# Latent attention's queries made two tiles ahead, and weight reads placed after the first attention's last scores

## What was changed

In `mla`: `window` now places the product, the square, the sum and the scaling of the tile two ahead (`tiles`, which also run from the first half into the second) in pairs 0 to 3, the norm and rotation of the next tile in pairs 0 and 1, and the transposes in pair 3 as before. `keys(0)` makes the queries of tile 0 and begins those of tile 1; between the halves no queries are made. In `gqa`: the reads of `wil`'s other columns and of `wig` become a step of their own, `fetch3`, after the last scores; parts of the last output product and the first latent product take other places around the last three pairs.

```diff
@@ -2958,6 +2958,8 @@
                 yield ("keys_end",)
             yield from slot
         todo, place = [], 0
+        first, second = ([("lat",) + x for x in m.order(i)] for i in range(2))
+        products = out_slots(NTT - 1)
         for g in range(-1, G + 1):
             if g + 1 < G:
                 n, p, _ = st.pairs[g + 1]
@@ -2965,13 +2967,20 @@
                     starts = list(itertools.accumulate((places(x) for x in range(g, g + 8)), initial=0))
                     todo, place = dealt(window(n), starts[-1] if n + 1 < NTT else 26, starts), 0
                 yield ("score", g + 1)
-            if g == G:
-                yield from gate_turns(NTT - 1)[0]
-                yield ("gTe", NTT - 1, 0)
             if g > 0:
                 yield ("weigh", g - 1)
                 if (g - 1) % 4 == 3:
                     yield ("consume", st.pairs[g - 1][0], (g - 1) // 4 % 2, g - 1)
+            if g == G - 2:
+                for slot in products[:4]:
+                    yield from slot
+            elif g == G - 1:
+                yield ("scores_end", g)
+                yield ("lat", "fetch3")
+                yield from first
+                for slot in products[9:13]:
+                    yield from slot
+                yield gate_turns(NTT - 1)[0][0]
             if g < G:
                 for u in range(places(g)):
                     if g >= 0 and u == 0 and not st.by_transfer(g):
@@ -2979,6 +2988,10 @@
                     if place < len(todo):
                         yield from todo[place]
                     place += 1
+                    if g == G - 3 and u == 3:
+                        yield gate_turns(NTT - 1)[0][1]
+                    elif g == G - 3 and u == 4:
+                        yield ("gTe", NTT - 1, 0)
                     if g + 1 < G and u == exp_at(g, 0):
                         yield ("exp", g + 1, 0)
                     if g + 1 < G and u == exp_at(g, 1):
@@ -2993,24 +3006,19 @@
                     if g + 1 < G and st.by_transfer(g + 1) and u == places(g) - 1:
                         yield ("move_a", g + 1)
         yield ("attention_end", G - 1)
-        first, second = ([("lat",) + x for x in m.order(i)] for i in range(2))
-        products = out_slots(NTT - 1)
-        yield ("gT", NTT - 1, 1)
-        yield from first[:1]
-        yield ("gTe", NTT - 1, 1)
-        for slot in products[:8]:
+        yield from (("gT", NTT - 1, 1), second[0], ("gTe", NTT - 1, 1))
+        for slot in products[4:9]:
             yield from slot
-        yield from first[1:]
-        yield from products[8]
-        yield from second
-        for slot in products[9:]:
+        yield from second[1:]
+        for slot in products[13:]:
             yield from slot
 
+    late_banks = {("gT", NTT - 1, 1): 4, ("o", NTT - 1, 1): 2}
     turns_of_banks, around, own = {False: itertools.cycle((4, 5)), True: itertools.cycle((5, 6))}, [False], {}
 
     def claim(*what):
 
-        own[what] = next(turns_of_banks[around[0]])
+        own[what] = late_banks[what] if what in late_banks else next(turns_of_banks[around[0]])
         return own[what]
 
     def pe_product(kind, n, lhs, w, half, kk, ready):
@@ -3054,10 +3062,11 @@
                 m.t["dead"], m.feed.junk_free = t["mm"], t["q", NTT - 1]
                 m.feed.x_free, m.feed.h_free = feed.x_free, [t["mm"], t["qb"]]
             ahead[0](*x)
+        elif kind == "scores_end":
+            for b in range(5):
+                free[b] = st.t["exp", x[0], 1]
         elif kind == "attention_end":
             around[0] = False
-            for b in range(5):
-                free[b] = st.t["exp", x[0], 1]
             free[7] = st.free7
             m.feed.junk, m.feed.junk_free, m.feed.banks, m.feed.own_banks[2] = m.junk, st.weighed.at, (4, 5), (4, 3)
         elif kind == "keys_end":
@@ -3574,6 +3583,7 @@
             sp.e.dma_start(rope, a["c_rope"].rearrange("(n p) c -> p n c", p=P)[:, :, 128:192]).then_inc(*row_in.up(16))
         elif kind == "fetch2":
             sp.e.dma_start(m.wil[:, :, 0:288], wv[:, :, 0:288]).then_inc(*kv_in.up(16))
+        elif kind == "fetch3":
             sp.e.dma_start(m.wil[:, :, 288:672], wv[:, :, 288:672]).then_inc(*q_in.up(16))
             sp.e.dma_start(m.wig, wv[:, :, 672:1696]).then_inc(*g_in.up(16))
         elif kind == "weights2":
@@ -3619,6 +3629,7 @@
     dve.e.tensor_scalar(qn, qn, -96 ** -0.5, None, ALU.mult).then_inc(*normed.up())
     t_qn = normed.at
     t["OT"] = FREE
+    t["queries read"] = [t["qk"]]
 
     def key_source(c):
         return k.ps[:, 1024 * (c % 2):1024 * (c % 2) + 1024].rearrange("p (h d) -> p h d", h=8)
@@ -3626,7 +3637,7 @@
     def key_square(c):
         return Pb[1][:, 512 * (c % 2):512 * (c % 2) + 512].rearrange("p (h d) -> p h d", h=8)
 
-    def queries(hh, n):
+    def begun(hh, n):
         for part in range(2):
             for kk in range(3):
                 yield ("mmq", hh, n, part, kk)
@@ -3639,12 +3650,21 @@
         yield from rest(2)
         yield ("qscale", n)
         yield None
+
+    tiles = [(hh, n) for hh in range(2) for n in range(NT)]
+
+    def queries(hh, n):
+        yield from begun(hh, n)
         yield ("qnorm", n)
         yield None
         yield ("qplain", hh, n)
         yield from rest(2)
         yield ("qadd", hh, n)
         yield None
+        yield from (("qturn", hh, n, 0), ("qTe", hh, n, 0))
+        yield None
+        yield from (("qturn", hh, n, 1), ("qTe", hh, n, 1))
+        yield None
 
     def last_gate(hh):
         yield ("gT", hh, NT - 1)
@@ -3653,7 +3673,7 @@
         yield None
 
     def keys(hh):
-        bg = itertools.chain(() if hh else queries(hh, 0), last_gate(0) if hh else ())
+        bg = last_gate(0) if hh else itertools.chain(queries(0, 0), begun(0, 1))
         for c in range(NTT):
             if not hh or c > 1:
                 yield ("key", hh, c)
@@ -3670,15 +3690,13 @@
                 yield from slots(bg)
         yield ("wk", 1) if hh == 0 else ("wo",)
         yield from (s for s in bg if s)
-        yield from (("qturn", hh, 0, 0), ("qTe", hh, 0, 0))
         yield ("kturn", hh, NTT - 2)
-        yield from (("qturn", hh, 0, 1), ("qTe", hh, 0, 1))
         yield ("kscale", hh, NTT - 1)
         yield ("kTe", hh, NTT - 2)
         yield from (("kturn", hh, NTT - 1), ("kTe", hh, NTT - 1), ("keys_all",))
 
-    def query_bank(n, part):
-        return 5 + part if n else 5
+    def query_bank(hh, n, part):
+        return 5 if hh == 0 and n < 2 else 5 + part
 
     def pe_program(kind, *x):
         if kind == "latturn":
@@ -3713,7 +3731,7 @@
             lo, hi = ((0, 512), (512, 768))[part]
             pe.wait_ge(*t["wq", hh])
             pe.wait_ge(*t["qa"])
-            b = query_bank(n, part)
+            b = query_bank(hh, n, part)
             pe.wait_ge(*free[b])
             ins = pe.e.matmul(k.bank(b)[:, 0:hi - lo], qaT[:, kk, P * n:P * n + P], wqb[:, kk, lo:hi], start=kk == 0, stop=kk == 2)
             if kk == 2:
@@ -3822,8 +3840,9 @@
             hh, n, part = x
             lo, hi = ((0, 512), (512, 768))[part]
             act.wait_ge(*t["mmq"])
-            act.wait_ge(*t["qk"])
-            b = query_bank(n, part)
+            for tok in t["queries read"]:
+                act.wait_ge(*tok)
+            b = query_bank(hh, n, part)
             act.e.activation(qk[:, lo:hi], k.bank(b)[:, 0:hi - lo], ACT.Copy).then_inc(*evac_a.up())
             t["qe"] = free[b] = evac_a.at
         elif kind == "consume":
@@ -3833,12 +3852,12 @@
             act.e.activation(OT, k.bank(7).rearrange("p (j t) -> p j t", j=4), ACT.Copy).then_inc(*evac_a.up())
             t["st"].free7 = t["O", n] = evac_a.at
 
-    def scores_read(n):
-        return tuple(t["st"].t["scored", 4 * n - 1, x] for x in ("A1", "B2")) if n else (t["qT free"],)
+    def scores_read(hh, n):
+        return tuple(t["st"].t["scored", (4 * n - 1) % (4 * NT), x] for x in ("A1", "B2")) if n or hh else (t["qT free"],)
 
     def act_turn_out(hh, n, half):
         act.wait_ge(*t["qturn"])
-        for tok in scores_read(n):
+        for tok in scores_read(hh, n):
             act.wait_ge(*tok)
         b = 5 + half
         act.e.activation(qN, k.bank(b).rearrange("p (j t) -> p j t", j=4), ACT.Copy).then_inc(*evac_a.up())
@@ -3903,6 +3922,7 @@
             dve.wait_ge(*t["qk"])
             dve.e.tensor_tensor(qdr, bc(qr, 2, 2), bc(r8, 2, 2), ALU.add).then_inc(*normed.up())
             t["q", hh, n] = t["tmp"] = normed.at
+            t["queries read"] = [normed.at, t["q plain", hh, n]]
         elif kind == "qTe" and not x[2]:
             dve_turn_out(*x)
         elif kind == "max":
@@ -3986,18 +4006,22 @@
 
 
 
-        at = {}
-        if n + 1 < NT:
-            for part in range(2):
-                at[part, "after product"] = [("mmq", hh, n + 1, part, kk) for kk in range(3)] + [("qe", hh, n + 1, part)]
-            at[1, "after flips"] = [("qsquare", n + 1), ("qsum", n + 1), ("qscale", n + 1)]
```

(24 more changed lines are left out.)

## The program it belongs to

```python
def gqa_attend(q, k, v):
    s = jnp.einsum('bqhgd,bkhd->bhgqk', q, k).astype(jnp.float32) * (GQA_HEAD_DIM ** -0.5)
    p = jax.nn.softmax(s, axis=-1).astype(v.dtype)
    return jnp.einsum('bhgqk,bkhd->bqhgd', p, v)

def mla_attend(q_nope, q_rope, k_nope, k_rope, v):
    s = (jnp.einsum('bqhd,bkhd->bhqk', q_nope, k_nope)
         + jnp.einsum('bqhr,bkr->bhqk', q_rope, k_rope)).astype(jnp.float32) * ((MLA_NOPE + MLA_ROPE) ** -0.5)
    p = jax.nn.softmax(s, axis=-1).astype(v.dtype)
    return jnp.einsum('bhqk,bkhd->bqhd', p, v)

def mla_mixer(h, hc, p, cos, sin, with_ctx_out):
...
    def q_heads(q_a, n):
        q = (rms_norm(q_a, p["q_a_norm"]) @ p["w_q_b"]).reshape(B, n, MLA_HEADS, MLA_NOPE + MLA_ROPE)
        q = rms_norm(q, p["q_norm"])
        return jnp.split(q, [MLA_NOPE], axis=-1)

    cuts = [MLA_KV_LORA, MLA_CTX_COLS, MLA_CTX_COLS + MLA_Q_LORA]
    kv_a, k_r, q_a, g = jnp.split(h @ p["w_in"], cuts, axis=-1)
...
    q_nope, q_rope = q_heads(q_a, S)
    q_rope = apply_axial_rope(q_rope, cos, sin)
...
    o = sweep_query_blocks(lambda qn, qr: mla_attend(qn, qr, kn_all, kr_all, v_all), q_nope, q_rope)
    y = (o.reshape(B, S, MLA_WIDTH) * jax.nn.silu(g)) @ p["w_out"]
```

## Where the time went without the edit

| what | us |
|---|---|
| median of 3 runs (3255.34 to 3260.09) | 3257.22 |
| the profiled execution's own time | 3260.83 |
| its span | 3259.4 |
| TensorE busy in it | 3064.0 (94%) |
| VectorE busy | 1739.5 (53%) |
| ScalarE busy | 1000.8 (31%) |
| GpSimd busy | 935.1 (29%) |
| 2600 to 2650, latent attention: TensorE / VectorE / ScalarE / GpSimd busy | 46.70 / 42.45 / 21.39 / 24.44 |
| 2800 to 2850, between its halves: the same | 42.69 / 18.52 / 12.25 / 20.38 |
| 2160 to 2200, end of the first attention: TensorE / VectorE busy | 26.66 / 20.48 |
| the same: granted TensorE clock, share of full, in its two halves of 20 us | 0.66, 0.83 |
| the same: DMA busy share, in its two halves | 0.91, 0.88 |

### One profiled run, no edit

The page is one execution under the profiler, slowest core; times in us unless marked ns, Lnnn a source line. Parts: engine busy times, 40 slices in busy tenths (PEclk is TensorE's granted clock), DMA queues, the critical chain, the costliest instruction groups (busy, mean ns, idle before and its releaser), DMA issues.

```text
span 3259.4 us, 52945 instructions
## 1 busy us (share of the span) xinstructions
PE 3064.0 (94%) x21185; PEld 1716.5 (53%) x21185; DVE 1739.5 (53%) x2514; ACT 1000.8 (31%) x1679; POOL 935.1 (29%) x1023
## 2 busy tenths in 40 slices
PE   9999999999999999999999999978998898888989
PEld 4565566665533333344555555545554566456654
DVE  2556665654411111933666666654223788578852
ACT  2333333321111111443333433332212343334420
POOL 0322233221100001411434444423103455344520
PEclk9999999999999999999999999989999999999999
DMA  3022022032599989940334343363200445234441
GB/s 127 27 72 72 27 66 73 14 133 88 200 338 346 384 305 368 396 120 13 103 106 116 106 117 105 104 203 95 86 7 13 99 118 129 59 103 116 118 117 66
DMA packets 189259, 428.39 MB, mean 131 GB/s; under 512 B 37734, under 2 KB 80166, under 8 KB 175830
## 3 DMA queue, kind: packets, MB, share of 16 engines
q1 hardware_dynamic: 139936, 336.77, 32.3%
q10 hardware_dynamic: 42166, 63.07, 6.2%
q0 software_dynamic: 6912, 25.17, 2.1%
HBM read 345.67 MB, written 55.10 MB: 123 GB/s over the span
## 4 chain that ended last, share of the span: by engine, by line
PE 33%; DVE 6%; SPq 4%; POOL 3%; ACT 2%; issue 2%; DMA 1%; ACTq 0%; POOLq 0%; DVEq 0%
PE ps L3021 8%; PE ps L2375 5%; PE ps L3043 4%; SPq L2444 4%; PE ps L4073 3%; PE ps L3433 3%; DVE sb L2299 2%; PE ps L3778 2%; PE ps L3765 1%; POOL sb L2110 1%; PE ps L3422 1%; PE ps L3718 1%; PE ps L3413 1%; POOL sb L2457 1%; DVE sb L2414 1%
## 5 line engine op out<-in xcount | busy, mean ns | idle before, releaser
L3021 PE MATMUL ps<-sb 128*128 128x512 f32 x960 | 435.2, 601 | 8.9 <-DVE sb L3228 4.8
L2299 DVE STREAM_TRANSPOSE sb<-sb 128x1280 f32<-128x1280 f32 x256 | 373.7, 1492 | 75.9 <-ACT sb L2292 71.2
L467 PE MATMUL ps<-sb 128*128 128x512 f32 x704 | 345.4, 610 | 0.6 <-ACT sb L669 0.6
L2375 PE MATMUL ps<-sb 128*64 128x128 f32 x5248 | 323.8, 278 | 18.7 <-DMA sb<-sb 18.3
L2375 PEld LDWEIGHTS ps<-sb 128*64 128x64 f32 x5248 | 288.9, 139 | 67.0 <-issue 43.2
L2337 POOL COPY sb<-sb 32x640 f32<-32x640 f32 x256 | 200.4, 783 | 348.7 <-DVE sb L2299 307.3
L2282 DVE TENSOR_REDUCE sb<-ps 128x2 f32<-128x2560 f32 (+1 forms) x80 | 191.8, 2397 | 177.6 <-PE ps L3043 177.6
L3021 PEld LDWEIGHTS ps<-sb 128*128 128x128 f32 x960 | 175.6, 190 | 206.6 <-issue 194.8
L2292 ACT ACTIVATE sb<-ps,sb 128x1280 f32<-128x1280 f32 (+1 forms) x160 | 183.6, 1153 | 261.9 <-DVE sb L2282 244.6
L2110 POOL TENSOR_TENSOR sb<-sb 128x1 f32<-128x1 f32 (+3 forms) x114 | 131.1, 1151 | 449.9 <-DVE sb L2106 448.6
L2457 POOL COPY sb<-sb 32x640 f32<-32x640 f32 x256 | 189.6, 740 | 236.8 <-DVE sb L2299 225.0
(11 more groups left out here) (390 smaller groups left out, 4630.1 us busy)
## 6 DMA issues: line engine op xcount, KB each, us to landing
sb<-sb SPq DMA_DIRECT2D x1280, 80.0 KB, 2.1
sb<-in_exp_gate SPq DMA_DIRECT2D x65, 1024.0 KB
sb<-in_exp_up SPq DMA_DIRECT2D x65, 1024.0 KB
sb<-in_exp_down SPq DMA_DIRECT2D x65, 1024.0 KB
sb<-in_l_w_mod ACTq DMA_DIRECT2D x12, 2048.0 KB, 17.0
sb<-sb ACTq DMA_DIRECT2D x256, 80.0 KB, 2.5
d_ys<-sb ACTq DMA_DIRECT2D x32, 512.0 KB, 4.2
d_ys<-sb SPq DMA_DIRECT2D x64, 256.0 KB, 6.7
```

The lines of the kernel that those rows point to most:

```text
L467: ins = pe.e.matmul(k.bank(6 + half), wt[i % 2][:, kk, :], xT[:, kk, half_of(half)], start=kk == 0, stop=kk == 7)
L2299: self.k.dve.e.transpose(self.of_head(g, b), self.of_head(g, b)).then_inc(*self.flipped.up())
L2375: ins = k.pe.e.matmul(k.bank(7)[64 * b:64 * b + 64, o:o + 128], values(c, b), turned[:, b, c], start=c == 0, stop=c == nk - 1, skip_group_ ...
L3021: ins = pe.e.matmul(k.bank(b), lhs[:, kk, :], w[:, kk, 512 * half:512 * half + 512], start=kk == 0, stop=kk == 7)
```

## Forecast, written ahead of the run

The prediction took the chain of scores waiting for the previous pair's exponentials to bound latent attention, 7.83 us a pair. Sum: 3257 - 25 (tiles) - 4 (between halves) - 9 (end of first attention) = 3219, stated as 3221 us, range 3197 to 3242.

## On the chip

The kernel now needs 0.66% less time.

The kernel after took 3236.35 us (median of 4 runs, 3230.44 to 3240.74), beside 3258.49 for the kernel before (4 runs, 3255.34 to 3260.09). The ratio is 0.9934, with a 95% interval of 0.992 to 0.9949: faster by 22 us. The profiled execution after took 3238.35 us, with a span of 3237.1.

What follows compares the result with a forecast made beforehand.

Steps and rivals of the forecast that it cites:

- 29 us to latent attention: Latent attention: 25 us from 14 tiles and 4 us from the stretch between the halves.
- 9 to the end of the first: End of the first attention: wait and slow clock go with later weight reads, output products fill idle time; 9 us.
- one wait of 5.32 us: End of the first attention: values' product waited 5.32 us for its blocks, then ran 4.53 against 2.40; this should go.
- the filling: End of the first attention: output products fill idle time, counted within the 9 us.
- the late reads hold the last blocks' moves and stall the first latent products: End of the first attention into latent attention: part of the strongest opposite case, about 3268 us; chance of slower 0.04.
- the forecast was 25 us: Latent attention's tiles: 1.8 us a tile saved, times 14 tiles, 25 us.
- I give back 1.0 and expect 1.8 us a tile, times 14 tiles: Latent tiles: can take 1.1 in pair 0 and 1.7 in pair 3, less 1.0 for busy VectorE and its moved steps.
- The chain on TensorE, VectorE and ScalarE: Latent attention: each pair's scores wait for the previous pair's exponentials; 7.83 us a pair where nothing else is in the way.
- VectorE as the limit of the tile: Latent tiles: VectorE limits, moved steps stretch the chain by their full length; opposite case about 3268 us, slower 0.04.
- the sum of squares: Latent tiles, VectorE: now ahead of pair 0's maxima, one reason for giving back 1.0 us a tile.
- the forecast was 4 us: Between the halves: queries' product and transposes leave a stretch where TensorE partly idles; 4 us gained.

## Afterwards

### Why the prediction was right in direction and range, and where its steps missed

The main cause of the measured 22 us is the end of the first attention, not latent attention. With the whole part of the change there, and latent attention as before, the kernel took 3239.74 us against 3257.34 (ratio 0.9955, 0.994 to 0.9971); the complete change took 3236.35 (ratio 0.9934, 0.992 to 0.9949). These intervals overlap, so no gain of the latent part is shown in the kernel's time.

That the forecast of 3221 us had the measured time in its range (3197 to 3242) is in part luck. It gave 29 us to latent attention and 9 to the end of the first. The traces show about 2 us for the one (10.1 in the halves and 1.6 between them, less 9.8 in the keys stage) and 19.5 for the other, so two misses of opposite sign met.

**The end of the first attention: the forecast was 9 us, the traces show 19.5.** The mechanism was as forecast, the term was sized at half. The forecast counted one wait of 5.32 us and one product that was slower than usual by 2.13 us, and had 1.5 us left for all else. With the reads alone moved, the kernel took 3247.49 us (ratio 0.9969) and the last scores 67.7 us in place of 76.1. In the kernel before, the blocks' move was issued on the same SyncE queue just behind 6.8 MB of reads: its last transfer landed 15.61 us after its issue, where the median of such transfers around it is 2.5, and the granted clock was 0.66 and 0.83 in the two stretches of 20 us there. The kernel after has 0.74 and 1.00 in the same stretches. The page "DMA: Bandwidth & Descriptors" of the Trainium skill says in "Queues, rings and completion order" that each DMA engine consumes a ring's descriptors in order; the 15.61 us agree with that, and so do four transfers of the same kind that ScalarE issued at the same time on its own queue and that landed after 5.9 to 6.7 us. The larger miss is the filling. The forecast put output products into idle time and had no price for it of its own. In the kernel before, TensorE's waits of 1.67 and 6.43 us for the last blocks' DMA and the slow product behind them (4.32 against 2.40) sum to 10.0 us, and the stretch from the last scores to the first gate product went from 55.0 us to 44.1 in the kernel after. It stays at 55.0 with the reads alone moved and is 44.1 when the filling is added, with latent attention still as before.

**The late reads do not stall the latents.** The forecast named as a danger that the late reads hold the last blocks' moves and stall the first latent products. Neither came. SyncE issued the reads at 2234.71 and 2235.37 in the kernel after, behind the last move. The query columns landed 7.6 us later, and the query product of the latents at 2258.09 has no wait ahead of it; the gate's 4 MB landed 17.2 us after their issue, at 2252.6, ahead of the gate product at 2264.14.

**Latent attention's tiles: the forecast was 25 us, the traces show 3.0 and 7.1.** The step that failed is "I give back 1.0 and expect 1.8 us a tile, times 14 tiles", where 1.0 is what VectorE's moved steps were to cost. The chain on TensorE, VectorE and ScalarE was read rightly: the best tiles of the kernel after that also begin queries two ahead take 32.56 and 32.82 us, near 34.23 - 1.8 = 32.43. What the forecast left out is the move of the blocks, the transfers that bring each pair's transposed exponentials into place for the product with the values. Each pair has 12 transfers, and SyncE issues one after another. In the kernel after, the queue's timeline has this row:

```profile
2559.82 40.20 SPq L2444 DMA_DIRECT2D sb<-sb  x60
```

That is 0.67 us an issue, so 8.04 a pair and 32.2 a tile. The tile before took 34.23 us and left SyncE 2 us of air; the new tile wants 32.4 and leaves none. From 2550 to 2710 SyncE waited 11.2 us for transposes in the kernel before and 7.8 in the kernel after. The chain of waits of the kernel after shows a move that became the path:

```profile
2642.97 2.91 DVE sb L2299 x2
...
2645.89 0.51 SPq L2444
...
2648.97 1.33 SPq L2444
...
2653.51 2.06 DMA sb<-sb
2655.57 0.04 issue
2655.62 2.40 PE ps L2375 x40
2658.02 1.91 PE ps L3736 x4
2659.93 1.50 PE ps L3783 x8
```

From the end of the transposes at 2645.88 it is 9.7 us to the product with the values: 12 issues, one of them of 1.33 us, and a landing of 2.06. The values' product and the query product behind it then delay the next scores. Pair 0 so took about 9.1 us in most tiles, no less than the 8.95 before, with one of 12.27. The test is the kernel after with 2 of the 12 issues on ScalarE: pair 0 fell to 8.10 in seven of the eleven tiles that begin queries, SyncE's waits for transposes in 2550 to 2710 rose to 27.2 us, TensorE's waits for DMA over latent attention from 25.5 us to 4.8, the two halves from 522.6 us to 512.4, and the kernel to 3230.36 us (ratio 0.9914, 0.9897 to 0.9931; the runs overlap with those of the kernel after, 3230.44 to 3240.74). With that the halves save 20.3 us of the 25 forecast. The page "DMA: Bandwidth & Descriptors" of the Trainium skill says in "Issuing engines are not separate DMA queues" that several issuing engines only save the time of the issue, which is usually small beside the DMA. Here the saved issue time decides: 12 issues in a row take 8.04 us, longer than a landing of 2.1 us, which is SyncE's median with the two issues moved and without.

The two halves also did not get the same work. The kernel before makes the queries of 7 tiles in each half; the kernel after begins 8 in the first and 6 in the second, since one tile's start moved into the keys stage. Part of the difference between 3.0 and 7.1 us is probably that; no run separates it.

The rival explanation, VectorE as the limit of the tile, does not hold for that loss. VectorE's steps were the same in the kernel with two issues moved. Nor does the sum of squares, which now stands ahead of pair 0's maxima, lengthen that pair. The seventh tile of the second half in the kernel after has it too, and only lacks the query product on TensorE:

```profile
3053.25 1.56 PE L3783 MATMUL ps<-sb 32*128 32x256 f32 x12 [1.13 <-ACT sb L2430]
3055.07 0.91 DVE L3907 TENSOR_REDUCE sb<-sb 128x8 f32<-128x768 f32 x1
...
3061.11 1.56 PE L3783 MATMUL ps<-sb 32*128 32x256 f32 x12 [0.41 <-ACT sb L2430]
```

Its pair 0 took 7.86 us. The 8.10 us elsewhere are TensorE's own: scores, values' product and a query product of 1.98 us without a gap. With two issues moved, the pairs of a typical tile took 8.10, 8.29, 7.96 and 8.17 us, 1.7 less than 34.23 in all. So the forecast's 1.8 us a tile is right once SyncE keeps up, and its price for VectorE's moved steps was not the step that failed. Moving the gate's product behind the transposes, so that pair 2's blocks leave sooner, left the kernel's time as it was (3236.73, 3233.65 to 3245.12).

**The keys stage: the forecast had no term, and it cost 9.8 us.** The diff makes the second tile's queries begin in the first keys stage, and puts the first tile's transposes in its middle. The stage took 56.5 to 57.0 us in the three kernels with the old latent part and 66.8 to 67.7 in the four with the whole new one. With only the transposes put back at its end it took 61.7. So 5.1 us come from the place of the transposes, where TensorE waited in order 4.86 us for a VectorE step and ran slow products behind it. The other 4.7 are near a tile's query products, 2.81 + 1.46 = 4.3 us of TensorE, since the second tile's product now stands there; the first half's first tile, which got shorter by only 1.0 (36.40 to 35.42), did not give them back. That the 4.7 us are this product was not tested by a run of its own.

**Between the halves: the forecast was 4 us.** The two traces differ by 1.6 (75.9 to 74.3), but the two other kernels with the old latent part took 73.3 and 72.8 there. So no gain can be shown. In the kernel after, TensorE waits 5.14 us there for the blocks of the pair before the last: the query product that stood in that wait before is gone.

### What to carry to other kernels

When steps are moved out of a loop's long iterations, work out what every other queue needs per iteration, issuing queues of DMA too, because the new period may be below it: here 48 issues of 0.67 us set 32.2 us. Large reads on the queue that also carries small, urgent moves can hold those until the reads have landed, as here, so they belong behind the last such move. A step put early into an in-order engine's program costs its wait to all that stands behind it, even where the engine seems to have room.

### What the runs showed of the hardware that was not expected

A SyncE issue of an 80 KB transfer between partitions takes 0.59 us at the median and 0.51 at the least, and some take up to 2.15 us (235 such issues between 2582 and 2748 in the kernel after). ScalarE's issues cost about as much, 1.41 us for two and 2.75 for four, and hold its own instructions up for that time. In the kernel before, the issue right behind the 4 MB read took 4.61 us, the longest of its 80 KB issues. Transfers of 80 KB issued behind large reads landed 14.3 to 19.2 us later on SyncE's queue and 5.9 to 6.7 us later on ScalarE's, issued in the same microseconds.
